# The last 12 tokens' v as plain fp32 in four column groups of TensorE, and attention's tables loaded in the u stage

### What does this kernel compute?

```python
def sgu_mixer(h, w_in, ln_g, ln_b, w_s, b_s, w_out):
    z = jax.nn.gelu(h @ w_in)                 # h = rms_norm(x); 1024 -> 4096
    u, v = jnp.split(z, 2, axis=-1)           # 2048 and 2048
    v = layer_norm(v, ln_g, ln_b)
    # chunks of 128 tokens, 8 groups of 256 columns
    mixed = jnp.einsum('gts,bnsgc->bntgc', w, vp) + b_s.T[:, :, None]
    return (u * mixed) @ w_out, v
```

### What was edited?

Row tile 2 now holds only the last 12 tokens. Its operand `xt` is x times the gain in fp32, made by VectorE in two steps, and it is multiplied by the unsplit chunk in `raw`. Row block k of the eight goes to PSUM rows 32 (k mod 4) and up, so that four blocks stand in four column groups, and k and k + 4 add up in the same one. ScalarE copies groups 1 to 3 out of PSUM, VectorE adds them and group 0, and the gelu follows. GpSimd's copies are gone. For chunks 0 to 7 a buffer of `raw` is loaded anew only after TensorE's last product with it; before, VectorE's split was enough. The loads of the conv tables, the masks and attention's small inputs move from the v stage behind those of chunks 10 and 12.

```diff
@@ -23,9 +23,9 @@
 Q0 = WIN
 M = N - Q0
 TAIL = 2 * WIN
-TB = (0, WIN, N - 64)
-TW = (128, 128, 64)
+TB = (0, WIN, TAIL)
 NL = N - TAIL
+TW = (128, 128, NL)
 
 
 RAW, SPLIT = 3, 3
@@ -223,15 +223,11 @@
             wsr = sb("wsr", [128, GROUPS, WIN + NL], stack=s)
             bs = sb("bs", [128, GROUPS, N], stack=s)
             mb = sb("mb", [128, 2, N], stack=s)
-
-            v_low = mb[0:64, :, :].rearrange("p a n -> p (a n)")[:, 0:512]
+            ends = sb("ends", [NL, 3, 512], stack=s)
+            xt = sb("xt", [128, KD, NL], stack=s)
             with ExitStack() as s2:
                 wmask = sb("wmask", [128, WIN + NL], stack=s2)
             gh = sb("gh", [128, KS, N], f32r, s)
-            def x_end(k):
-
-                return gh[:, KS // 2 + k // 2, 128 * (k % 2):128 * (k % 2) + 128]
-
             with ExitStack() as s2:
                 u = sb("u", [128, KS, N], stack=s2)
             gl = sb("gl", [128, KS, N], f32r, s)
@@ -508,7 +504,7 @@
                 before = chunk_before(q)
                 if before is None and slot_of(q) >= RAW:
                     sp.wait_ge(products, TILE_END["out", KD - 1])
-                elif before is not None and plain_blocks(before):
+                elif before is not None and (before < VCH or plain_blocks(before)):
                     sp.wait_ge(products, CHUNK_END[before])
                 elif before is not None:
                     sp.wait_ge(w_lo, split_index(before) + 1)
@@ -532,21 +528,24 @@
             ln_load(0)
             ln_load(1)
             load(RAW + 1)
-            sp.dma_start(table[:, :], table_in).then_inc(table_ld, 16)
-            sp.dma_start(conv[:, :, :, :, :], conv_in).then_inc(conv_ld, 16)
-            sp.dma_start(past[:, :, :, :, :], past_in).then_inc(conv_ld, 16)
             load(RAW + 2)
-            for dst, src in ((rot[:, :, :], rot_in), (qk_gain[:, :], qk_gain_in), (sinks[:, :], sinks_in.partition_broadcast(128)),
-                             (sink_rows[:, :], sink_rows_in), (kc[:, :, :], cache_kt), (vc[:, :], cache_v)):
-                sp.dma_start(dst, src).then_inc(attn_ld, 16)
-            sp.dma_start(k_kept, cache_k_rows).then_inc(kv_out, 16)
-            sp.dma_start(v_kept, cache_v_rows).then_inc(kv_out, 16)
             for q in range(RAW + 3, CHUNKS):
                 load(q)
 
                 g = q - (VCH - 1) - RAW - 1
                 if 2 <= g < GROUPS:
                     ln_load(g)
+                if q == VCH + 2:
+                    sp.dma_start(conv[:, :, :, :, :], conv_in).then_inc(conv_ld, 16)
+                    sp.dma_start(past[:, :, :, :, :], past_in).then_inc(conv_ld, 16)
+                    sp.dma_start(table[:, :], table_in).then_inc(table_ld, 16)
+                if q == VCH + 4:
+                    for dst, src in ((rot[:, :, :], rot_in), (qk_gain[:, :], qk_gain_in),
+                                     (sinks[:, :], sinks_in.partition_broadcast(128)), (sink_rows[:, :], sink_rows_in),
+                                     (kc[:, :, :], cache_kt), (vc[:, :], cache_v)):
+                        sp.dma_start(dst, src).then_inc(attn_ld, 16)
+                    sp.dma_start(k_kept, cache_k_rows).then_inc(kv_out, 16)
+                    sp.dma_start(v_kept, cache_v_rows).then_inc(kv_out, 16)
                 if q == CHUNK0["out"] + 4:
                     sp.wait_ge(v_bias, GROUPS)
                     sp.dma_start(v_rows, v[SM - TB[2]:SM - TB[2] + NT, 2, :]).then_inc(rows_out, 16)
@@ -587,17 +586,19 @@
                     if b == 0 and t == 0:
                         pe.wait_ge(h_lo, k + 1)
                     if b == 0 and t == 2:
-                        pe.wait_ge(ends_in, k + 1)
+                        pe.wait_ge(ends_full, half + 1)
                     if half == 0 and kk == 0 and b >= 2:
                         pe.wait_ge(v_gelu, 3 * (b - 2) + V_TAKES.index(t) + 1)
                     tok = slice(TB[t], TB[t] + TW[t])
                     high, low = (w[:, q % SPLIT, 512 * kk:512 * kk + 512] for w in (wh, wl))
-
-                    pairs = ((xh[:, k, tok], high), (xh[:, k, tok], low), (xl[:, k, tok], high)) if t < 2 else \
-                        ((x_end(k), high), (x_end(k), low))
-                    for n, (a, w) in enumerate(pairs):
-                        ins = pe.matmul(ps[:, bank, :], a, w, start=k == 0 and n == 0, stop=k == 7 and n == len(pairs) - 1,
-                                        skip_group_check=True)
+                    if t < 2:
+                        for n, (a, w) in enumerate(((xh, high), (xh, low), (xl, high))):
+                            ins = pe.matmul(ps[:, bank, :], a[:, k, tok], w, start=k == 0 and n == 0, stop=k == 7 and n == 2,
+                                            skip_group_check=True)
+                    else:
+                        row = 32 * (k % 4)
+                        ins = pe.matmul(ps[row:row + NL, bank, :], xt[:, k, :], raw[:, q % RAW, 512 * kk:512 * kk + 512],
+                                        start=k < 4, stop=k >= 4, skip_group_check=True)
                     if half == 1 and kk == 3:
                         ins.then_inc(products, 1)
                 if half == 0:
@@ -608,8 +609,8 @@
                 pe.wait_ge(summed, KD * (n + 1))
                 if n == 0:
                     pe.wait_ge(consts, 1)
-                    for t, row in ((0, 0), (1, 0), (2, 0), (2, 64)):
-                        pe.matmul(ps[row:row + TW[t], 6, 300 + t:301 + t], acc[:, TB[t]:TB[t] + TW[t]], ones[:, 0:1],
+                    for t in range(3):
+                        pe.matmul(ps[0:TW[t], 6, 300 + t:301 + t], acc[:, TB[t]:TB[t] + TW[t]], ones[:, 0:1],
                                   start=True, stop=True, skip_group_check=True)
                 pe.matmul(ps[:, 6, cols(n)], ones[:, :], acc[:, cols(n)], start=True, stop=True,
                           skip_group_check=True).then_inc(ssq, 1)
@@ -893,20 +894,24 @@
             def tok_root():
 
                 norm_root(act, 0)
-                act.activation(rtok[:, :], ps[:, 6, 300:303], ACT.Sqrt, scale=1.0 / D, bias=eps[:, :]).then_inc(root_tok, 1)
+                act.activation(rtok[:, 0:2], ps[:, 6, 300:302], ACT.Sqrt, scale=1.0 / D, bias=eps[:, :])
+                act.activation(rtok[0:NL, 2:3], ps[0:NL, 6, 302:303], ACT.Sqrt, scale=1.0 / D,
+                               bias=eps[0:NL, :]).then_inc(root_tok, 1)
 
             def v_take(b):
                 act.wait_ge(products, TILE_END["v", b, 2])
                 if b:
                     act.wait_ge(v_gelu, 3 * b - 1)
-                act.activation(v_low, ps[64:128, (3 * b + 2) % 6, :], ACT.Copy).then_inc(v_half, 1)
+                for i in range(3):
+                    ins = act.activation(ends[:, i, :], ps[32 * i + 32:32 * i + 32 + NL, (3 * b + 2) % 6, :], ACT.Copy)
+                ins.then_inc(ends_in, 1)
                 for t in V_TAKES:
                     act.wait_ge(products, TILE_END["v", b, t])
                     src, rows = ps[:, (3 * b + t) % 6, :], slice(0, 128)
                     if t == 2:
-                        act.wait_ge(v_added, b + 1)
+                        act.wait_ge(ends_added, b + 1)
                         act.wait_ge(consts, 2)
-                        src, rows = v_low, slice(0, 64)
+                        src, rows = ends[:, 0, :], slice(0, NL)
                     act.activation(v[rows, t, 512 * b:512 * b + 512], src, ACT.Gelu_apprx_tanh,
                                    scale=rtok[rows, t:t + 1]).then_inc(v_gelu, 1)
 
@@ -1045,17 +1050,27 @@
 
         @block.vector
         def _(dve):
+            dve.wait_ge(gain_ld, 16)
             for m in range(KD):
+                if m in (0, 4):
+                    dve.wait_ge((x_ld, x_ld2)[m // 4], 16)
+                    rows = slice(m, m + 4)
+                    dve.tensor_tensor(xt[:, rows, :], x[:, rows, TAIL:N],
+                                      gains[:, 0, rows].unsqueeze(2).to_broadcast([128, 4, NL]), mult).then_inc(ends_full, 1)
                 norm_lo(dve, 0, m)
                 if m in (1, 4, 7):
                     split_lo(dve, m // 3)
             norm_recip(dve, 0)
             dve.wait_ge(root_tok, 1)
-            dve.reciprocal(rtok[:, :], rtok[:, :]).then_inc(rstd_tok, 1)
+            dve.reciprocal(rtok[:, 0:2], rtok[:, 0:2])
+            dve.reciprocal(rtok[0:NL, 2:3], rtok[0:NL, 2:3]).then_inc(rstd_tok, 1)
 
             def v_stat(b):
-                dve.wait_ge(v_half, b + 1)
-                dve.tensor_tensor(v_low, v_low, ps[0:64, (3 * b + 2) % 6, :], add).then_inc(v_added, 1)
+                dve.wait_ge(ends_in, b + 1)
+                dve.tensor_tensor(ends[:, 0, :], ends[:, 0, :], ps[0:NL, (3 * b + 2) % 6, :], add)
+                dve.tensor_tensor(ends[:, 1, :], ends[:, 1, :], ends[:, 2, :], add).then_inc(ends_first, 1)
+                dve.wait_ge(ends_first, b + 1)
+                dve.tensor_tensor(ends[:, 0, :], ends[:, 0, :], ends[:, 1, :], add).then_inc(ends_added, 1)
```

(6 more changed lines are left out.)

### What does the profiler show before the change?

One profiled execution on the slowest core, in us unless ns is written; L12 is line 12 of the kernel. 1 busy time (PEld: TensorE's weight loads), 2 busy tenths in 40 slices (PEclk: granted clock), 3 DMA queues, 4 the chain that ended last, 5 costly groups with the idle time before them and its releaser, 6 DMA issues.

```text
span 604.4 us, 10582 instructions; the slowest of 8 cores (599.2 to 604.4 us)
## 1 busy us (share of the span) xinstructions
PE 571.4 (95%) x4298; PEld 545.0 (90%) x4298; DVE 418.2 (69%) x688; ACT 282.8 (47%) x419; POOL 141.3 (23%) x194
## 2 busy tenths in 40 slices
PE   0999998999999999999999989999889999999998
PEld 0888898999999999989989989999868999999998
DVE  2645569998775588888788875545564699999300
ACT  4654462335364456545645555332442775664100
POOL 3800018773133000000000012221311343233100
PEclk9999999999999999999999999999978999999999
DMA  8895434664664355545545576584703999999991
GB/s 242 283 298 196 145 140 122 171 179 150 196 200 144 124 157 173 172 140 166 182 141 155 182 210 216 156 240 128 215 1 112 266 274 273 261 265 260 272 276 26
DMA packets 20593, 113.46 MB, mean 188 GB/s; under 512 B 2712, under 2 KB 6680, under 8 KB 7608
## 3 DMA queue, kind: packets, MB, share of 16 engines
q1 hardware_dynamic: 20544, 112.78, 62.3%
HBM read 111.40 MB, written 1.61 MB: 187 GB/s over the span
## 4 chain that ended last, share of the span: by engine, by line
PE 60%; DVE 19%; ACT 10%; issue 8%; DMA 2%; POOL 0%; DVEq 0%; SPq 0%; ACTq 0%; POOLq 0%
PE ps L646 15%; DVE wl L356 10%; PE ps L599 10%; PE ps L655 9%; PE ps L652 8%; ACT wh L348 8%; PE ps L649 7%; PE ps L650 6%; ACT cb L948 2%; DVE u L1088 2%; DVE v L1067 2%; DMA raw<-stream 2%; DVE a_ring L1147 1%; DVE fs L1179 1%; DVE u L1073 1%
## 5 line engine op out<-in xcount | busy, mean ns | idle before, releaser
L356 DVE TENSOR_TENSOR wl<-raw,wh 128x2048 fp32r<-128x2048 f32 (+1 forms) x71 | 160.3, 2261 | 88.9 <-ACT wh L348 88.9
L655 PE MATMUL ps<-xs,wl 128*128 128x268 f32 (+1 forms) x776 | 206.5, 266 | 0.0
L348 ACT ACTIVATE wh<-raw 128x2048 fp32r<-128x2048 f32 (+1 forms) x71 | 130.0, 1834 | 63.5 <-PE ps L655 35.4
L649 PE MATMUL ps<-xs,wh 128*128 128x268 f32 x512 | 149.4, 292 | 5.1 <-DVE wl L356 5.1
L655 PEld LDWEIGHTS ps<-xs,wl 128*128 128x128 f32 x776 | 147.0, 189 | 0.0
L650 PE MATMUL ps<-xs,wh 128*128 128x268 f32 x512 | 146.7, 286 | 0.0
L649 PEld LDWEIGHTS ps<-xs,wh 128*128 128x128 f32 x512 | 96.4, 188 | 8.5 <-DVE wl L356 8.3
L650 PEld LDWEIGHTS ps<-xs,wh 128*128 128x128 f32 x512 | 96.5, 189 | 0.1
L948 ACT ACTIVATE cb<-a_ring,conv 128x270 f32<-128x270 f32 (+1 forms) x66 | 35.8, 574 | 91.2 <-DVE a_ring L1147 91.2
L652 PE MATMUL ps<-xs,wh 128*128 128x280 f32 x264 | 66.8, 342 | 0.0
L1161 DVE SCALAR_TENSOR_TENSOR cb<-a_ring,conv,cb 128x270 f32<-128x270 f32 (+1 forms) x176 | 65.2, 434 | 0.0
(11 more groups left out here) (171 smaller groups left out, 1000.7 us busy)
## 6 DMA issues: line engine op xcount, KB each, us to landing
raw<-stream SPq DMA_DIRECT2D x84, 1024.0 KB, 6.1
extra<-stream SPq DMA_DIRECT2D x16, 1024.0 KB, 6.3
lngb<-ln_in SPq DMA_DIRECT2D x8, 256.0 KB, 6.5
x<-x_in SPq DMA_DIRECT2D x2, 536.0 KB, 7.4
bs<-bs_in SPq DMA_DIRECT2D x1, 1072.0 KB, 12.2
wsr<-ws_in SPq DMA_DIRECT2D x1, 560.0 KB, 15.8
y_out<-x SPq DMA_DIRECT2D x8, 70.0 KB, 6.6
table<-table_in SPq DMA_DIRECT2D x1, 516.0 KB, 17.8
```

The costliest lines, as they stand in the source:

```text
L348: act.activation(wh[:, i % SPLIT, c], chunk_buffer(q)[:, c], ACT.Copy).then_inc(w_hi, 1)
L356: dve.tensor_tensor(wl[:, i % SPLIT, c], chunk_buffer(q)[:, c], wh[:, i % SPLIT, c].bitcast(f32), sub).then_inc(w_lo, 1)
L649: pe.matmul(o, high, hi[:, k, c], start=k == 0, stop=False, skip_group_check=True)
L655: ins = pe.matmul(o, low, hi[:, k, c], start=False, stop=k == K - 1, skip_group_check=True)
```

### What were the times without the change?

| what | value |
|---|---|
| time, median of 3 runs | 605.11 us |
| the profiled execution's own time | 606.14 us |
| its span (slowest core) | 604.4 us |
| TensorE matmul busy | 571.4 us (95%) |
| VectorE busy | 418.2 us (69%) |
| ScalarE busy | 282.8 us (47%) |
| GpSimd busy | 141.3 us (23%) |
| TensorE matmuls of the v stage (L599) in the chain that ended last, start to end | 15.16 to 78.40 us |

### What happened to the run time?

The kernel now needs 1.5% more time.

The changed kernel takes 615.53 us (median of 10 runs) against 605.83 us for the kernel before (10 runs beside it): the ratio is 1.0154, 95% interval 1.0136 to 1.0172, some 9 us slower.

What follows compares the result with a forecast made beforehand. TensorE paces the v stage, then a chain leads to the normalisation: 70 + 8.4 + 6.4 + 1.3, about 86 us, 0.8 us earlier than before; VectorE bounds the stage after that. Forecast 604.3 us, range 600.5 to 610.

Steps and rivals of the forecast that it cites:

- The product's own price: v stage, TensorE: four column groups run side by side, a block about 1.0 us, eight 8 us, replacing 14.9 us.
- the strongest way to the slower side: v stage: groups run two at a time, block 1.8 us, kernel about 610.5 us; slower by over 0.2% had chance 0.34.
- What follows the last v matmul: Last v matmul to normalisation: 8.4 us, plus 6.4 us for chunk 10's load and 1.3 us of copies and adds.
- old chain: After the last v matmul: chunk 10's split on ScalarE, last v takes, statistics, then normalisation; 8.4 us.
- the end of the v stage, "near 70 us": TensorE's last v matmul near 70 instead of 78.4 us: stage 6.9 us shorter, perhaps 1 to 2 us more.
- the late loads inside the stage: v stage: ScalarE's takes, late behind loads, cost about 0.6 us at chunk 4, included in the 70 us.
- the late load reaches the path through ScalarE's order: End of v stage: ScalarE waits in order for chunk 10's load ahead of the takes, adding 6.4 us.
- nobody waits for the moved tables: Loads: the moved tables stand behind loads that nobody waits for; no cost was put on them.
- The 1 to 2 us from GpSimd's copies: v stage, chunk 0: GpSimd's copies no longer hold it up, which may give another 1 to 2 us.

### Why was the prediction wrong?

The prediction was 604.3 us with no measurable change as its likeliest case; the change made the kernel 1.54% slower (1.36 to 1.72%), 615.5 us.

The main cause is the later release of the weight buffers. The plain product reads the unsplit chunk, so a buffer is loaded anew only when TensorE has ended with it, not when VectorE has split it, and ScalarE waits for that load ahead of the take that is on the path. With this wait alone put into the kernel before, it took 614.8 us (ratio 1.015), as much as the whole change. With the new products kept, but reading the split high part so that the buffers are free early (the weights' low part is then left out for the last 12 tokens), it took 600.0 us, some 5.6 us less than before. In the changed kernel the late release delays the normalisation of v by 13.6 us (mean of the cores, 80.2 to 93.8 us): 7.6 of them ahead of the last v matmul and 6.0 behind it.

- **The product's own price was right.** It was forecast that four column groups run side by side, a block of four fp32 matmuls taking about 1.0 us. Two blocks in a row, 16 records, start 1.84 us before the next matmul, 0.92 us a block, about what one such matmul alone would take (0.87 us, an estimate from the last stage before the change, where a plain fp32 matmul of 139 columns takes two records of 0.118 us). The Trainium skill, TensorEngine Tiling (Array Packing), Key Properties, says that different tiles can run in parallel; the trace agrees. The outcome named as the strongest way to the slower side, groups running two at a time, did not happen, so the kernel became slower by another way than the one named.
- **What follows the last v matmul was right.** The prediction put 8.4 us of old chain, 6.4 us of waiting for chunk 10 and 1.3 us of extra copies and adds there, 16.1 us. Measured between the start of the last v matmul and the normalisation: 15.8 us, against 8.9 before. The copies and adds are 1.0 of it, the load about 5.9.
- **The step that failed is the end of the v stage, "near 70 us".** It took the late loads inside the stage to cost 0.6 us, at chunk 4, and the only price it had for a load was 6.1 us from issue to landing, the median of 84 loads on the page of the profile. That median fitted chunk 4 in neither kernel: it took 16 to 19 us on the eight cores before, and 10 to 16 us in the change. Before, it was issued at about 20 us and landed by 39.6 us, in time for the first take; in the change it is issued at about 31 us, behind 1.6 MB of tables that used to move earlier, and lands from 41.3 to 47.8 us, while from 20 to 24 us core 6's DMA engines stood idle (share 0.01). The first take came late, TensorE waited 2.7 to 8.4 us for it on the different cores, and its granted clock fell (on core 6 it was 0.50 from 50 to 54 us). The last v matmul started at 77.9 us (mean of the cores), 1.0 us later than before, where 70.3 us is reached with the early release. That is 7.6 us of the error, the largest part of it; another 1.4 us come from the cores, whose normalisation now starts anywhere from 90.6 to 98.0 us (85.0 to 86.9 before), since the slowest core sets the time (its span stands 3.8 us above the mean of the cores now, 2.4 us before).
- **That the late load reaches the path through ScalarE's order, ahead of the takes, was right for about half of the cost.** With the takes put ahead of the splits, on ScalarE and VectorE, and the loads as late as in the change, the kernel took 609.7 us, and the normalisation started 7.3 of the 13.6 us earlier. Part of the rest is TensorE waiting for the late split itself, 6.1 us at chunk 4 on the slowest core, a path that the prediction did not have.
- **That nobody waits for the moved tables was right.** With them put back into the v stage, it took 615.3 us.
- **The 1 to 2 us from GpSimd's copies did not exist.** Chunk 0's 32 products took 10.05 us before, where 0.232 us each would be 7.4 us, but TensorE has no wait for GpSimd there in the profile. Up to about 20 us the matmuls stand 0.43 us apart in both kernels, the spacing seen again with the clock granted at 0.50 after the gap; the profile's row for this stretch has the granted clock at 1.00, so the lower clock at the start is read from the spacing alone. Chunk 0 with its 28 products now takes 9.2 us (14.76 to 23.92 us on core 6), less by just the cheaper block. With the early release the last v matmul is 6.6 us earlier than before, not 8.4.

The Trainium skill, TensorE: Matmul & The Clock Gate, section What's actually happening, has the throttled state as the default that activity releases. The trace agrees: granted 1.00 before TensorE's gap at 45 us, 0.50 from 50 to 54 us, 1.00 again from 58 us, and once more 0.50 to 0.57 around the gap at 100 us. The prediction left this out.

That chunk 4 lands slowly because of the 1.6 MB ahead of it is shown: with these issued behind it, it landed 5 to 8 us after its issue. But then chunk 5 came 7.7 us late, and the kernel still took 613.3 us. What stays open is why the tables and the chunk beside them move so slowly, and how much of that is eight cores loading at once.

### What carries over to other kernels?

When an operand is read from a streaming buffer later than before, price the buffer's release and not only the product: write down when each load is issued, landed and split, and follow it into every in-order engine that waits for it. Take the time from issue to landing of that very load from the trace, with what is issued ahead of it, and not a median over all loads: here the median was 6.1 us and chunk 4's own time 16 to 19 us before the change. When an issue is held back, the time in which the DMA engines then stand idle is lost. Look at what stands behind the waiting instruction in its engine's program, since the split itself had time to spare and the take behind it had not.

### What did the runs show of the hardware?

The plain product of the change on core 6, two blocks in a row and the matmul behind them:

```profile
37.58 1.91 PE L600 MATMUL ps<-raw,xt 128*12 128x512 f32 x16
39.42 0.50 PE L596 MATMUL ps<-wh,xs 128*128 128x512 f32 x1
```

- Four fp32 matmuls of 512 columns in four column groups of TensorE, 12 columns of weights each, take 0.92 us, where the profile counts eight records of 0.59 us each.
- 1.6 MB of small tables and two chunks of 1 MB, issued within 9 us on every core, moved on core 6 at 150, 243, 174 and 87 GB/s in the four stretches of 4 us from 24 to 40 us, at shares of 0.48, 0.96, 0.82 and 0.93 of the DMA engines; before, a share of 0.95 went with 339 GB/s (32 to 36 us). A full share says little of the rate.
- One wait, changed in one line, spread the cores: the start of the normalisation differs by 1.8 us over the eight cores before, by 7.4 us in the kernel before with the late release alone (89.6 to 97.0 us), and by as much in the change.
